# Modulation units: some of their row blocks multiplied on TensorE instead of VectorE, and three changes of order

## The edit

Some row blocks of a modulation unit are left to TensorE. `BLOCKS_1` and `BLOCKS_2` say how many of the eight blocks VectorE still takes, for each unit; TensorE multiplies the others directly, with a window that holds the vector's values in one column, into the same PSUM row ahead of the sum of `acc`. The buffer part that holds such a block is released by TensorE. Besides, in the mixer the second projection unit is asked for ahead of modulation unit 4, and VectorE takes unit 4 after the first convolution instead of before the first gated product; the output projection waits for its mixed inputs pair by pair; and in the last feed-forward half TensorE does all high products of a weight piece and then all low ones.

```diff
+BLOCKS_1 = ((4, 6, 7, 6, 7, 8, 8, 8), (8, 7, 7, 6, 7, 8, 8, 8))
+BLOCKS_2 = (7,) * 8 + (8,) * 4
...
+        hot_2 = sb("hot_2", [P, HOT + ROWS])
...
+        def vector_blocks(blk, l, n):
+
+            return BLOCKS_1[l][n] if blk == 0 else BLOCKS_2[n % len(BLOCKS_2)]
+
+        def parts_before(blk, l, n):
+
+            first_one = 0 if blk == 0 else n // len(BLOCKS_2) * (sum(BLOCKS_2) - len(BLOCKS_2))
+            blocks = BLOCKS_1[l][:n] if blk == 0 else BLOCKS_2[:n % len(BLOCKS_2)]
+            return first_one + sum(blocks) - len(blocks)
...
                 ada_unit(0, l, a.w_ada, 3)
+                group_unit(0, l, WIN_1[1], a.w_in, WIN_GROUPS[1])
                 ada_unit(0, l, a.w_ada, 4)
-                for u in (1, 2):
-                    group_unit(0, l, WIN_1[u], a.w_in, WIN_GROUPS[u])
+                group_unit(0, l, WIN_1[2], a.w_in, WIN_GROUPS[2])
...
-            def row_sum(n, slot, bank, row, start):
+            def row_sum(n, slot, bank, row, start, blk=0, l=0, unit=None, extra=0, window=None):
 
                 pe.wait_ge(S.ada_acc, n + 1)
+                first_k = vector_blocks(blk, l, n) if unit is not None else KD
+                for k in range(first_k, KD):
+                    if k == 6 or k == first_k:
+                        wait_landed(pe, blk, l, unit, extra, (k // 6,))
+                    last = row_of(bank, wada(unit)[:, k, :], hot(window(k), row), start and k == first_k)
+                    if k in (5, 7):
+                        last.then_inc(free[unit % RING][k // 6], 1)
+                start = start and first_k == KD
                 row_of(bank, acc[:, slot, :], hot(onehot, row), start).then_inc(S.ada_sum, 1)
...
-                    for k in (2 * q, 2 * q + 1):
-                        for c in range(2):
-                            for g in range(2):
-                                cols = slice(c * P, (c + 1) * P)
-                                mm(ps[:, 2 * g + c, :], hi[:, g, k % 2, cols], hsp[:, :, k, :], start=(k == 0),
-                                   stop=False)
-                                last = mm(ps[:, 2 * g + c, 0:T], lo[:, g, k % 2, cols], hsp[:, 0, k, :], start=False,
-                                          stop=(k == KD - 1))
+                    quads = list(itertools.product((2 * q, 2 * q + 1), range(2), range(2)))
+                    for k, c, g in quads:
+                        mm(ps[:, 2 * g + c, :], hi[:, g, k % 2, c * P:(c + 1) * P], hsp[:, :, k, :], start=(k == 0),
+                           stop=False)
+                    for k, c, g in quads:
+                        last = mm(ps[:, 2 * g + c, 0:T], lo[:, g, k % 2, c * P:(c + 1) * P], hsp[:, 0, k, :],
+                                  start=False, stop=(k == KD - 1))
...
-                    row_sum(u - AHEAD, (u - AHEAD) % 2, 4, u - AHEAD, start=(u == AHEAD))
+                    row_sum(u - AHEAD, (u - AHEAD) % 2, 4, u - AHEAD, u == AHEAD, 0, l, ADA_1[u],
+                            window=lambda k: chot[:, k, :])
...
                     if i == 2:
                         ada_later(3)
-                    elif i == 3:
+                    elif i == 5:
                         ada_later(4)
...
-                pe.wait_ge(S.mix, 4)
+                def mixed(k):
+
+                    if j == 0 and c == 0 and k % 2 == 0:
+                        pe.wait_ge(S.mix, k // 2 + 1)
+                    return ga[:, k, :]
...
-                                row_sum(i * 4 + j + 12 * l, j % 2, 3, i * 4 + j, start=(i == 0 and j == 0))
+                                row_sum(i * 4 + j + 12 * l, j % 2, 3, i * 4 + j, i == 0 and j == 0, 1, l,
+                                        ADA_2[AHEAD + j], i * 2, lambda k: hot_2[:])
...
-                for k in range(k0, k1):
+                blocks, before_it = vector_blocks(blk, l, n), parts_before(blk, l, n)
+                for k in range(k0, min(k1, blocks)):
...
-                    last.then_inc(S.ada_part if k < KD - 1 else S.ada_acc, 1)
+                    last.then_inc(S.ada_part if k < blocks - 1 else S.ada_acc, 1)
                 if k1 == KD:
                     eng.wait_ge(S.ada_acc, n + 1)
-                    release(eng, unit)
+                    release(eng, unit, (0, 1) if blocks == KD else (0,) if blocks >= 6 else ())
...
+                if l:
+                    own.link(v_.memset(chot, 0.0))
+                    own.link(v_.tensor_copy(chot[:, :, HOT:HOT + 1], cvec[:, 0:KD].unsqueeze(2)))
...
                 ada1(3)
-                ada1(4)
                 glu(0)
                 conv(0)
+                ada1(4)
                 glu(1)
...
+            own.link(v_.memset(hot_2[:], 0.0))
+            own.link(v_.tensor_copy(hot_2[:, HOT:HOT + 1], c2[:, KD - 1:KD]))
```

More of the change, by code:

```diff
@@ L1246, in _ @@
                         last = project(ps[:, j, c * T:(c + 1) * T],
-                                       lambda k: w3(unit)[:, j % 3, k, c * P:(c + 1) * P], lambda k: ga[:, k, :])
+                                       lambda k: w3(unit)[:, j % 3, k, c * P:(c + 1) * P], mixed)
                     last.then_inc(S.o_t, 1)
@@ L2093, in ada_unit @@
                     else:
-                        eng.wait_ge(S.ada_part, n * (KD - 1) + k)
+                        eng.wait_ge(S.ada_part, before_it + k)
                         last = v_.scalar_tensor_tensor(acc[:, slot, :], w[:, k, :], cond[:, k:k + 1],
                                                        acc[:, slot, :], ALU.mult, ALU.add)
-                    last.then_inc(S.ada_part if k < KD - 1 else S.ada_acc, 1)
+                    last.then_inc(S.ada_part if k < blocks - 1 else S.ada_acc, 1)
                 if k1 == KD:
                     eng.wait_ge(S.ada_acc, n + 1)
-                    release(eng, unit)
+                    release(eng, unit, (0, 1) if blocks == KD else (0,) if blocks >= 6 else ())
             def opening_unit(u):
```

## The program it belongs to

```python
def first_block(...):
    c_act = jax.nn.silu(c)
    for l in range(DEPTH):                       # 2 layers
        mod = c_act @ w_ada[l] + b_ada[l]        # 1024 -> 6 * 1024
        sh1, sc1, g1, sh2, sc2, g2 = jnp.split(mod, N_MOD, axis=-1)
        h = modulate(rms_norm(x, mixer_norm_g[l]), sh1, sc1)
        proj = h @ w_in[l]
        ...                                      # a * sigmoid(g), 31-tap convolution, layer norm; pooling
        mixed = gate_a * y_a + gate_b * y_b
        x = x + g1[:, None, :] * (mixed @ w_out[l])
        ...                                      # experts, with sh2, sc2, g2

def swiglu(h, w_gate, w_up, w_down):
    return (jax.nn.silu(h @ w_gate) * (h @ w_up)) @ w_down

def second_block(...):
    c_act = jax.nn.silu(c)
    for l in range(DEPTH):                       # 2 layers
        mod = (c_act @ ada_w[l] + ada_b[l])[:, None, :]          # 1024 -> 9 * 1024
        sh1, sc1, g1, sh2, sc2, g2, sh3, sc3, g3 = jnp.split(mod, N_MOD_2, axis=-1)
        h = rmsnorm(x, norm_pre[l, 0]) * (1.0 + sc1) + sh1
        y = swiglu(h, ffn_w_gate[l, 0], ffn_w_up[l, 0], ffn_w_down[l, 0])
        x = x + 0.5 * g1 * rmsnorm(y, norm_post[l, 0])
        ...                                      # attention mixer, second feed-forward half
```

## Where the time went without the edit

| what | before |
|---|---|
| time, median of 3 runs | 2009.44 us (2009.16 to 2013.86) |
| profiled execution, its time / its span | 2017.75 / 2016.0 us |
| busy: TensorE, VectorE, ScalarE | 94%, 64%, 36% of the span |
| mean granted TensorE clock | 0.973 of full speed |
| DMA, mean over the span | 271 GB/s |
| one block on VectorE (`acc`, 128x768), mean | 1.018 us, x196 and x63 |
| in 1050 to 1100 us (a first feed-forward half): TensorE, VectorE busy, DMA share | 47.45 us, 41.48 us, 0.97 |
| in 100 to 150 us (first mixer): TensorE, VectorE busy, DMA share | 43.51 us, 44.56 us, 0.42 |

### Its profile

The page is one execution under the profiler, slowest core; times in us unless marked ns, Lnnn a source line. Parts: engine busy times, 40 slices in busy tenths (PEclk is TensorE's granted clock), DMA queues, the critical chain, the costliest instruction groups (busy, mean ns, idle before and its releaser), DMA issues.

```text
span 2016.0 us, 29168 instructions
## 1 busy us (share of the span) xinstructions
PE 1902.9 (94%) x11531; PEld 1488.3 (74%) x11531; DVE 1289.0 (64%) x2006; ACT 734.7 (36%) x1248; POOL 70.0 (3%) x111
## 2 busy tenths in 40 slices
PE   5989799998999799998999999999999999999998
PEld 3877644554887545555988887899988888878887
DVE  5989433335999323434788767666668887575555
ACT  2021222223021222223433466544464336555445
POOL 0200000000100000000000002000000000110000
PEclk7999799999999799999999999999999999999999
DMA  9948799997858799998599942667638895526651
GB/s 353 332 137 323 314 400 413 407 415 276 289 181 321 299 408 411 411 412 307 203 337 353 284 125 85 231 240 261 216 126 307 308 353 160 147 75 205 202 188 41
DMA packets 266966, 547.11 MB, mean 271 GB/s; under 512 B 31042, under 2 KB 187212, under 8 KB 242252
## 3 DMA queue, kind: packets, MB, share of 16 engines
q1 hardware_dynamic: 266828, 545.19, 74.7%
HBM read 544.08 MB, written 4.22 MB: 272 GB/s over the span
## 4 chain that ended last, share of the span: by engine, by line
PE 61%; DVE 21%; DMA 7%; ACT 4%; issue 3%; SPq 3%; POOL 1%; DVEq 0%; ACTq 0%; POOLq 0%
PE ps L882 11%; PE ps L806 8%; DMA ring<-in_ffn_w_up_dram 7%; DVE arena L2245 7%; DVE acc L2095 6%; PE ps L983 6%; PE ps L719 4%; PE ps L763 4%; PE ps L834 3%; PE ps L765 3%; PE ps L764 3%; PE ps L793 3%; DVE wsp L2164 3%; SPq L454 2%; PE ps L795 2%
## 5 line engine op out<-in xcount | busy, mean ns | idle before, releaser
L2164 DVE TENSOR_TENSOR wsp<-ring,wsp 128x1024 fp32r<-128x1024 f32 x264 | 321.5, 1223 | 172.7 <-ACT wsp L1637 166.6
L1637 ACT ACTIVATE wsp<-ring 128x1024 fp32r<-128x1024 f32 x264 | 277.2, 1056 | 320.4 <-PE ps L765 185.0
L763 PE MATMUL ps<-hsp,wsp 128*128 128x256 f32 x1120 | 320.4, 286 | 15.6 <-DVE wsp L2164 12.2
L765 PE MATMUL ps<-hsp,wsp 128*128 128x256 f32 x1120 | 317.7, 284 | 0.0
L764 PE MATMUL ps<-hsp,wsp 128*128 128x256 f32 x1120 | 317.7, 284 | 0.0
L719 PE MATMUL ps<-arena,ring 128*128 128x256 f32 x1280 | 286.4, 385 | 8.0 <-POOL arena L2964 3.0
L719 PEld LDWEIGHTS ps<-arena,ring 128*128 128x128 f32 x1280 | 245.3, 193 | 47.2 <-issue 8.7
L806 PE MATMUL ps<-wsp,asp 128*128 128x512 f32 x1056 | 255.1, 394 | 0.3
L882 PE MATMUL ps<-ring,hpick 128*64 128x512 f32 x1024 | 230.8, 604 | 7.9 <-issue 7.9
L763 PEld LDWEIGHTS ps<-hsp,wsp 128*128 128x128 f32 x1120 | 215.4, 192 | 24.4 <-issue 20.4
L806 PEld LDWEIGHTS ps<-wsp,asp 128*128 128x128 f32 x1056 | 194.1, 188 | 48.4 <-DVE wsp L2164 8.2
(11 more groups left out here) (285 smaller groups left out, 2662.5 us busy)
## 6 DMA issues: line engine op xcount, KB each, us to landing
ring<-in_w_expert_gate_dram SPq DMA_DIRECT2D x64, 1024.0 KB, 9.7
ring<-in_w_expert_up_dram SPq DMA_DIRECT2D x64, 1024.0 KB, 12.0
ring<-in_w_expert_down_dram SPq DMA_DIRECT2D x64, 1024.0 KB, 10.4
ring<-in_ada_w_dram SPq DMA_DIRECT2D x48, 1152.0 KB, 9.8
ring<-in_ffn_w_gate_dram SPq DMA_DIRECT2D x44, 1024.0 KB, 11.9
ring<-in_ffn_w_up_dram SPq DMA_DIRECT2D x44, 1024.0 KB, 14.0
ring<-in_ffn_w_down_dram SPq DMA_DIRECT2D x44, 1024.0 KB, 5.1
ring<-in_w_ada_dram SPq DMA_DIRECT2D x32, 1152.0 KB, 11.7
```

Source lines behind the costliest of these rows:

```text
L763: mm(dst, hi, v_hi, start=start, stop=False, skip_group_check=True)
L765: return mm(dst, lo, v_hi, start=False, stop=stop, skip_group_check=True)
L1637: act_(split_part(at % SPLITS, 0, n), piece(unit, n), ACT.Identity).then_inc(S.whi, 1)
L2164: v_.tensor_tensor(split_part(at % SPLITS, 1, n), piece(unit, n), split_part(at % SPLITS, 0, n, F32), ALU.subtract).then_inc(S.wlo, 1)
```

## Timing with the edit

New time over old: 1.0052, so slower.

The changed kernel takes 2020.58 us (median of 5 runs, 2017.54 to 2024.26); the kernel before took 2009.44 in the same comparison (2007.65 to 2013.86). The ratio is 1.0052, 95% interval 1.0035 to 1.0068: slower by 0.5%, about 10.5 us.

The account below looks back on a forecast made before the run. It took VectorE's path as the mixers' main bound and DMA transfers (0.97 of the engines) as the first feed-forward halves'. Sum: 2009.4 + 0 (mixers) + 8 (halves), last half 0, shaded to 2015 us; range 2000 to 2026.

Parts of the forecast that it names:

- The main cause: First feed-forward halves: slot's last part freed by TensorE, next unit's request 2 to 3 us later, 8 us lost.
- The size: First feed-forward halves: late request partly covered by the transfer ahead, 0.5 us lost a unit, 8 units in each half: 8 us.
- One block less on VectorE: First feed-forward halves: transfers take 0.97 of the DMA engines, so one block less buys at most 0.5 us a unit.
- An added block: Mixers: a unit's sum costs TensorE 0.53 us for one row, so an added block costs about 0.5 us.
- First mixer: First layer: product can start 8.2 us sooner, 2 us gained to the last convolution; 1 to 2 us off later.
- Second mixer: Second layer: product can start 2.5 us sooner, 4.7 us lost to the last convolution; 1 to 2 us off later.
- The reordered products of the last half: Last feed-forward half: the products keep their count, so 0.
- The strongest way to the other side: Feed-forward loop at VectorE's pace, queue covers late release: 0.5 us gained on 16 units, 4 in first mixer, 1998 us; faster 0.26.

Follow-up runs that it names:

- second profile of before: The kernel before run once more with no edit, for a profile of a typical execution: 2013.76 us, ratio 0.9994 [0.9978, 1.0011].

## Review

### Why the prediction was right

Slower was forecast as the likeliest case, 2015 us in a range of 2000 to 2026; 2020.6 was measured. The parts added up to 2017.4 (0 for the two mixers, 8 us for the first feed-forward halves), and shading that to 2015 went the wrong way. The main cause was named, and holds: **in the first feed-forward halves the buffer of a modulation unit is now freed by TensorE behind the down products, and every transfer behind it goes out late.** The request for the next modulation unit left 4.26 us after that for the down weights, where it had left 0.63 us after. With the late release put into the kernel before and nothing else, all eight blocks on VectorE and no product added, the kernel took 1.0057 times as long as before [1.0034, 1.0080]; the changed kernel with these blocks multiplied ahead of the down products took 0.9985 [0.9968, 1.0003]. With these blocks back on VectorE and the rest of the change kept, the loss of 0.52% shrank to 0.14% (ratio 1.0014 [0.9996, 1.0031]): about 7.6 us went with them.

**The size, 0.5 us lost on each of 16 units, 8 us.** Against the changed kernel with these blocks back on VectorE the two halves were 3.7 and 3.9 us longer, 7.6 together (176.9 and 177.4 against 173.2 and 173.5). The forecast had the request 2 to 3 us late; it was 3.6 us (4.26 - 0.63), of which about 0.5 us a unit reached the time. The size came out, but not as an even loss on every unit. TensorE waited 2.3 and 2.6 us longer in a half for weights that VectorE had split (7.3 and 7.9 us against 5.0 and 5.3 with the blocks back). The rest, 1.3 to 1.4 us a half, lies with the granted clock, which the forecast did not have: in each half one step from a group of down products to the next took 21.8 us at a mean clock of 0.92, with a wait of TensorE in it (2.29 and 2.27 us), where with the blocks back it took 19.0 and 19.7 us at 1.00. Such a fall of the clock stands in all six halves of the three traces with the late release, and in one of the twenty halves of the ten other traces.

**One block less on VectorE buys at most 0.5 us a unit, since transfers take 0.97 of the DMA engines.** The size held, about: with the block ahead of the down products, and so the release early, the halves fell to 170.7 us, 2.1 and 3.1 to 4.4 us below the two profiled executions of before, 0.3 to 0.55 us a unit. The reason did not: it was not the DMA engines that set the floor. Between 1040 and 1110 us the chain of work that ended last had no transfer left there; TensorE's products filled it, 18.31 us from one group of down products to the next (1071.04 to 1089.35 us). Between 1040 and 1150 us TensorE was busy for all 110 us and the DMA share was 1.00, where it had been 0.98 in the second profile of before. A DMA share of 0.97 did not mean that DMA was the limit.

**An added block costs TensorE about 0.5 us.** An upper bound (a block's products started 0.32 us ahead of the sum behind them), and of no weight in the halves: the kernel before with the row sum done twice for each unit, four products more, gave a ratio of 1.0001 [0.9981, 1.0020].

**First mixer: 2 us gained to the last convolution, 1 to 2 behind it.** Measured 3.7 us in all (177.0 to 173.3), with the last convolution 2.8 us sooner: TensorE's sum behind it started 94.8 us after the first projection (39.48 to 134.28) instead of 97.6 (39.32 to 136.94). The step to the convolution was right; that the whole came out is luck, for a loss of 4.4 us that was not foreseen (unit 5, next paragraph) stood against gains not foreseen either, 1.5 us of them from the clock (the 32 records of the trace for the projection behind that sum took 7.07 us instead of 8.52).

**Second mixer: 4.7 us lost to the last convolution, 1 to 2 gained behind it.** Here the sum was mis-sized. The first part came out: 95.3 us (494.10 to 589.41) against 90.7 (498.33 to 589.00), 4.6 lost. Behind it no gain was left; another 1.3 us was lost, 5.9 in all. So the two mixers together cost about 2 us, not 0. Two things were missing in that step. First, the release that was followed in the halves was not followed here: modulation unit 5, of which VectorE now takes seven blocks, is freed by TensorE's sum too, so unit 7, which goes into the same buffer, was asked for late, and VectorE waited for its weights and for those of the unit after it. The timeline of VectorE in the changed kernel's second mixer shows unit 7 and the next:

```profile
616.89 0.62 DVE L2119 TENSOR_SCALAR acc<-ring,cvec 128x768 f32<-128x768 f32 x1 [3.35 <-DMA ring<-in_w_ada_dram]
...
635.06 0.62 DVE L2119 TENSOR_SCALAR acc<-ring,cnext 128x768 f32<-128x768 f32 x1 [5.06 <-DMA ring<-in_ada_w_dram]
```

With all eight blocks of unit 5 on VectorE again (and the feed-forward blocks back there in both kernels compared), the first mixer was 4.4 and the second 2.9 us shorter than with it split. In the first mixer the gain without this loss would have been some 8 us. Second, TensorE now idled ahead of the last sum of the convolution, and what came next ran at a lower granted clock. TensorE's timeline, the change in its second mixer:

```profile
589.41 0.86 PE L1229 MATMUL ps<-arena,ones 128*128 128x256 f32 x2 [4.79 <-DVE arena L2275]
590.06 8.64 PE L732 MATMUL ps<-arena,ring 128*128 128x256 f32 x32
```

and the same place before:

```profile
589.00 0.70 PE L1208 MATMUL ps<-arena,ones 128*128 128x256 f32 x2 [0.85 <-DVE arena L2245]
589.53 7.07 PE L719 MATMUL ps<-arena,ring 128*128 128x256 f32 x32
```

The same 32 records took 8.64 us instead of 7.07. With unit 4 of the second layer ahead of the gated product again, six of its blocks on VectorE, they took 7.07 us again, and the second mixer was 6.2 us shorter. With both mended, this and unit 5, it took 164.1 us, 4.5 less than before: there is a gain once these two losses are out of the way, but which of the change's other edits bring it no run shows.

**The reordered products of the last half: 0.** The last half became 1.6 us shorter, and they are the only edit there: the distance from one group of down products to the next went from 16.79 us (1930.52 to 1947.31) to 16.62 (1931.07 to 1947.69).

**The strongest way to the other side** (the halves at VectorE's pace, the late release covered by the queue, and 4 us won in the first mixer: 1998 us) did not come, for the queue covered only part of the late release. It is not far from what the kernel does once the releases are early: with the block ahead of the down products, unit 5 whole and unit 4 of the second layer back ahead of the gated product, it took 1994.6 us, a ratio to the kernel before of 0.9918 [0.9893, 0.9943].

What stays open: with the second mixer 5.9 us longer, the time from the router's first dispatch products to the first down products of the next half was 3.7 us shorter (682.80 to 978.34 against 681.11 to 980.34). That part of the loss was given back in or behind the experts; no run was made to tell why. Nor do the lengths of the stages, from one execution each, account for the whole: those named here are 7.0 us longer in all than in the first profile of before (-3.7 and +5.9 in the mixers, +4.1 and +2.3 in the halves, -1.6 in the last), while the medians differ by 11.1 us and the two profiled executions by 0.2 the other way.

### What to carry to other kernels

When work on a streamed buffer moves to another engine, its release moves too, to that engine's place in its own order; ask which request waits for it and how much is queued ahead. A few products cost nothing measurable here (1.0001 [0.9981, 1.0020]), a release behind a long group of products cost 0.6%, and with the products and their release ahead of that group the loss was gone. Moving a task behind the work that it holds up shortens the path through both only if that work can start sooner by more than the task takes: in the first layer it could start 8.2 us sooner and the task took 6.2 (2.8 us won), in the second 2.5 us sooner with a task of 7.2 (4.6 us lost).

### What the runs showed of the hardware

A semaphore increment that stood as an instruction of its own on TensorE did not wait for matmuls ahead of it in program order. The release set behind the down products in this way let SyncE's request go out at 1103.03 us, while these products ran (from 1099.41; the row sum behind them started at 1105.18), 0.63 us behind the request before it, as when VectorE gave it. Tied to a product of the row sum, the release left it 3.58 us behind (1093.78 to 1097.36).

Behind a stretch in which TensorE idled, its granted clock was lower than at the same place with little idling. In windows of the changed kernel (us, busy times of PE, PEld, DVE, ACT, POOL, then the clock, DMA share and GB/s), around the idle time ahead of that sum in the second mixer:

```profile
584.00:590.00 6.00, 1.21 (x5) 0.74 (x5) 5.00 (x11) 0.00 (x0) 0.00 (x0) 0.99 0.95 337
590.00:599.00 9.00, 9.00 (x36) 7.61 (x35) 8.06 (x11) 4.43 (x8) 0.00 (x0) 0.82 0.20 66
599.00:607.00 8.00, 8.00 (x39) 7.01 (x37) 5.73 (x8) 3.58 (x5) 0.00 (x0) 1.00 0.01 2
```

and before, where TensorE had idled for 0.85 us only:

```profile
589.00:598.00 9.00, 9.00 (x42) 7.94 (x43) 7.98 (x11) 5.52 (x9) 0.00 (x0) 1.00 0.74 270
```

The mean of 0.82 lies between the clock's two levels, 1.2 and 2.4 GHz; TensorE had been busy 1.21 of the 6 us ahead of it. The price is read from the rows of the projection above: 8.64 us instead of 7.07, so 1.6 us. The Trainium skill ("TensorE: Matmul & The Clock Gate", Part 1: The HAM clock gate) has the array at half rate after idling and at full rate under load; this trace agrees, with 0.82 behind 4.79 us of idle time and 1.00 from 599 us on. In the first mixer it went the other way: before, TensorE idled 5.74 us at that place and the clock was 0.84 behind it; after the change it idled 1.62 us and the clock stayed at 1.00:

```profile
138.00:147.00 9.00, 9.00 (x37) 7.68 (x36) 8.48 (x12) 4.67 (x8) 0.00 (x0) 0.84 0.03 9
```

```profile
135.00:143.00 8.00, 8.00 (x38) 7.04 (x38) 7.70 (x11) 5.24 (x9) 0.00 (x0) 1.00 0.64 229
```
